# MoE tokens for the next expert: fetched through a table in HBM and transposed, in place of a one-hot matmul

## The diff under test

After the routing, GpSimd works out for each token and each of its two choices the row of its slot in a new HBM table `tokens_by_slot`, and scatters the token's row of `xn` (4 KB) there with four indirect DMAs of 128 rows. A choice that has no slot goes to a spare row of its own. The first 672 rows of the table are set to zero early in the kernel. From turn 0 on ScalarE's queue loads the next expert's 64 or 96 rows into a tile `he` at step 2 of each turn, and TensorE transposes `he` where it multiplied by `pick` before: four transposes of 128x128 for each half in place of eight matmuls. VectorE's `pick_next` is gone; expert 0 is still gathered with one-hot matmuls.

```diff
--- before.py
+++ after.py
@@ -83,7 +83,8 @@
 K_IOTA = K_BEFORE + P
 K_LOWER = K_IOTA + SEQ
 K_KEY = K_LOWER + NE * NE
-K_ALL = K_KEY + NE
+K_SPARE = K_KEY + NE
+K_ALL = K_SPARE + 2 * NB
 
 
 SMALL = P // 2
@@ -97,7 +98,7 @@
 
 
 SHIFT = (NE - len(SMALL_AT)) * (WIDE - SMALL)
-ROWS = (NE - 1) * SMALL + SHIFT
+SPARE = NE * SMALL + SHIFT
 
 
 def first_row(rank):
@@ -127,7 +128,7 @@
 
 def trunk(nc, x, w_in, b_gate, w_q_up, w_kv_up, sinks, w_br_mla, w_br_swa, w_out, dense_w_gate, dense_w_up,
           dense_w_down, w_router, moe_w_in, moe_w_down, g_final, x_turned, gain_columns, consts,
-          mask_rows, out, rows_out):
+          mask_rows, out, by_slot, rows_out):
 
     units = []
     at = {}
@@ -253,11 +254,14 @@
             [o_raw + 8 * UNIT * i for i in range(R // 2)] + [o_o + 8192, o_qT, o_h] + [o_w + 8 * UNIT * i for i in range(S)])]
         o_bg = used[0]
         bg = place("bg", [P, 2, N], F32)
+        he = place("he", [P, D], F32, o_bg)
         gfin = place("gfin", [P, D], F32, o_bg)
         o_sx = used[0]
         sx = place("sx", [P, 2, N], F32)
         rt = place("rt", [P, 4, NB * HEADS * HALF], F32, o_sx)
+        o_pT = used[0]
         pT = place("pT", [P, 2, N], F32)
+        zero = place("zero", [P, D], F32, o_pT)
         cst = place("cst", [P, K_ALL], F32)
         gcol = place("gcol", [P, DEPTH * G_LAYER], F32)
         sk = place("sk", [P, DEPTH, HEADS], F32)
@@ -287,13 +291,12 @@
         flag = place("flag", [P, 1], I32, o_sx + 1504)
         posc = place("posc", [P, NB], F32, o_sx + 1536)
         combc = place("combc", [P, NB], F32, o_sx + 1568)
-        fit, row, turn_pos, row_out, kept, kept_comb, chosen, part = (
+        fit, row, row_in, row_out, kept, kept_comb, chosen, part = (
             place(f"slot_{n}", [P, NB, NE], F32, o_sx + 2048 + 64 * i) for i, n in enumerate(
-                ("fit", "row", "turn_pos", "row_out", "kept", "kept_comb", "chosen", "part")))
+                ("fit", "row", "row_in", "row_out", "kept", "kept_comb", "chosen", "part")))
         row_sum = place("row_sum", [P, NB], F32, o_sx + 2560)
         back_w = place("back_w", [P, 2, NB], F32, o_sx + 2592)
-        next_pos = place("next_pos", [P, NB], F32, o_sx + 2624)
-        is_next = place("is_next", [P, NE], F32, o_sx + 2688)
+        slot_in = place("slot_in", [P, 2, NB], I32, o_sx + 2624)
         slot_out = place("slot_out", [P, 2, NB], I32, o_sx + 2656)
         outdone = place("outdone", [P, NE, NE], F32, o_sx + 2720)
         taken = place("taken", [P, NE, NE], F32, o_sx + 2976)
@@ -378,7 +381,8 @@
         picked, gathered = sem("picked"), sem("gathered")
         he_hi, he_lo = sem("he_hi"), sem("he_lo")
         cw_T, cw_out = sem("cw_T"), sem("cw_out")
-        weighed = sem("weighed")
+        zero_set, zero_landed = sem("zero_set"), sem("zero_landed")
+        weighed, scattered, he_landed = sem("weighed"), sem("scattered"), sem("he_landed")
         rows_landed_out, weights_known, back_landed = sem("rows_out"), sem("weights_known"), sem("back_landed")
         pool_own = sem("pool_own")
 
@@ -395,6 +399,12 @@
 
         def times(e, per):
             return 0 if e is None else e * per
+
+        def spreads(n, e):
+            return 1 if n == 0 else e + 2
+
+        def spreads_here(n, e):
+            return n > 0 or e == NE - 1
 
         def in_main(u):
             return UM <= u < UM + NE * EU
@@ -627,6 +637,11 @@
                     sp.dma_start(xs[:], x[0].rearrange("(b p) d -> p b d", p=P)).then_inc(x_landed, 16)
                 if u == 4:
                     sp.dma_start(cst[:], consts).then_inc(const_landed, 16)
+                if u == 10:
+                    sp.wait_ge(zero_set, 1)
+                    sp.dma_start(by_slot[0:SPARE, :].rearrange("(e p) d -> p e d", p=WIDE),
+                                 zero[:WIDE].unsqueeze(1).broadcast_to([WIDE, SPARE // WIDE, D])
+                                 ).then_inc(zero_landed, 16)
 
             def expert_loads(base, e, which):
 
@@ -840,6 +855,8 @@
                     act.wait_ge(probs_T[l], f + 1)
                     if f >= 2:
                         act.wait_ge(pv_done[l], f - 1)
+                    if l == 0 and f == 0:
+                        act.wait_ge(zero_landed, 16)
                     nc.scalar.activation(pT[:, f % 2, :], T[f % 2][:], ACT.Copy).then_inc(probs_T_out[l], 1)
 
                 def o_high(i):
@@ -1004,6 +1021,10 @@
                         act.wait_ge(oe_dve, e)
                         r, w = first_row(RANK_AT[e - 1]), slots_of(e - 1)
                         act.dma_start(rows_out[r:r + w, :], oe[:w, :]).then_inc(rows_landed_out, 16)
+                    if following and j == 2:
+                        act.wait_ge(scattered, 16 * 2 * NB)
+                        r, w = first_row(RANK_AT[e + 1]), slots_of(e + 1)
+                        act.dma_start(he[:w, :], by_slot[r:r + w, :]).then_inc(he_landed, 16)
                     if j:
                         w = slots_of(e)
                         act.wait_ge(ff_T[1], EG * e + j)
@@ -1509,21 +1530,6 @@
                 nc.vector.tensor_tensor(comb[:], pe8[:], psum8[:].unsqueeze(2).broadcast_to([P, NB, NE]), ALU.mult
                                         ).then_inc(comb_ready, 1)
 
-            def pick_next(e):
-
-                r, w = RANK_AT[e], slots_of(e)
-                done(nc.vector.tensor_scalar(is_next[:], place_of[:], float(r), None, ALU.is_equal))
-                settle()
-                done(nc.vector.tensor_tensor(turn_pos[:], pos[:], is_next[:].unsqueeze(1).broadcast_to([P, NB, NE]),
-                                             ALU.mult))
-                settle()
-                done(nc.vector.tensor_reduce(next_pos[:], turn_pos[:], AX, ALU.add))
-                settle()
-                dve.wait_ge(gathered, 2 * e)
-                for b in range(NB):
-                    nc.vector.tensor_scalar(pick[:, b, :w], cst[:, K_IOTA:K_IOTA + w], next_pos[:, b:b + 1], None,
-                                            ALU.is_equal).then_inc(picked, 1)
-
             def choose(col, chosen_before):
 
                 nc.vector.tensor_copy(posc[:], past[:].rearrange("p b r e -> p b (r e)")[:, :, bass.ds(col, 1)].rearrange(
@@ -1626,8 +1632,6 @@
                         wide_gated(e, j)
                     if e == NE - 1 and 3 <= j < 3 + 2 * NB:
                         add_back((j - 3) // 2, (j - 3) % 2)
-                    if e < NE - 1 and j == 2:
-                        pick_next(e + 1)
                 if e:
                     dve.wait_ge(rows_landed_out, 16 * e)
                 if e == NE - 1:
@@ -2100,7 +2104,7 @@
 
             def gather(i, n, e):
 
-                pe.wait_ge(picked, NB * (n + 1) + NB * e)
+                pe.wait_ge(picked, 2 * spreads(n, e))
                 for kk in range(4):
                     k = 4 * i + kk
                     for b in range(NB):
@@ -2108,15 +2112,12 @@
                                                 pick[:, b], start=b == 0, stop=b == NB - 1)
                 last.then_inc(gathered, 1)
 
-            def gather_next(i, e):
-
-                w = slots_of(e)
-                pe.wait_ge(picked, NB * (e + 1))
+            def turn_tokens(i, e):
+
+                pe.wait_ge(he_landed, 16 * e)
                 for kk in range(4):
                     k = 4 * i + kk
-                    for b in range(NB):
-                        last = nc.tensor.matmul(T[0][:, kk * P:kk * P + w], xn[:, b, k * P:(k + 1) * P], pick[:, b, :w],
-                                                start=b == 0, stop=b == NB - 1)
+                    last = nc.tensor.transpose(T[0][:, kk * P:(kk + 1) * P], he[:, k * P:(k + 1) * P], ident)
                 last.then_inc(gathered, 1)
 
             def spread(b, banks, full):
@@ -2252,7 +2253,7 @@
                         turn_weights(1)
                     if e < NE - 1 and j == EG:
                         pe.wait_ge(he_hi, 8 * (e + 1) + 4)
-                        gather_next(1, e + 1)
+                        turn_tokens(1, e + 1)
                     if j < EG:
                         if j >= 2:
                             pe.wait_ge(ff_ready[1], EG * e + j - 1)
@@ -2260,7 +2261,7 @@
                             small_products(e, u + 1 + 2 * h, h, A[2 + j % 2], False)
                     if e < NE - 1 and j == EG - 1:
                         pe.wait_ge(ff_hi[1], EG * e + EG - 2)
-                        gather_next(0, e + 1)
+                        turn_tokens(0, e + 1)
                     if j:
                         down(e, j)
 
@@ -2376,6 +2377,7 @@
         @block.gpsimd
         def _(pool):
 
+            pool.memset(zero[:], 0.0).then_inc(zero_set, 1)
             pool.wait_ge(x_landed, 16)
             for src, dst in enumerate((qT, kT)):
                 pool.dma_start(dst[QK:AUG], mask_rows[:, src:src + 1, :].broadcast_to([NB, HEADS, SEQ])
@@ -2408,6 +2410,25 @@
                 settle()
 
             pool.wait_ge(routed, 1)
```

(26 more changed lines are left out.)

## The computation

```python
def moe_swiglu(h, w_router, w_gate, w_up, w_down):
    logits = (h @ w_router).astype(jnp.float32)
    top_vals, top_idx = lax.top_k(logits, TOP_K)
    top_w = jax.nn.softmax(top_vals, axis=-1)
    combine = jnp.sum(jax.nn.one_hot(top_idx, N_EXPERTS, dtype=jnp.float32) * top_w[..., None], axis=-2)
    y = jnp.zeros_like(h)
    for e in range(N_EXPERTS):      # w_gate, w_up: 1024 x 3584, w_down: 3584 x 1024, each expert
        y = y + combine[..., e:e + 1] * swiglu(h, w_gate[e], w_up[e], w_down[e])
    return y
```

## Where the time went without the edit

| | |
|---|---|
| time, median of 3 (lowest to highest) | 1377.48 us (1377.33 to 1378.03) |
| the profiled execution: time, span | 1378.03 us, 1376.1 us |
| PE busy | 1356.4 us, 99% of the span |
| VectorE, ScalarE, GpSimd busy | 492.8, 493.9, 12.9 us |
| DMA, whole span | 449.09 MB, 326 GB/s |
| q1 (the weight queue) | 66400 packets, 440.36 MB, 80.2% of 16 engines |
| q10 (ScalarE's queue) | 2016 packets, 4.61 MB, 0.9% |
| weight pairs of the experts | 168 loads of 2048 KB, median 21 us from issue to landing |
| chain that ended last | PE 89%, DVE 4%, DMA 3%, ACT 2% |

### Its profile

How to read it: one execution, slowest core, us unless ns; L and a number is a source line. 1 busy time by engine, 2 the same in 40 slices (tenths; PEclk the granted TensorE clock), 3 DMA queues, 4 the chain that set the end, 5 groups by cost and what they waited for, 6 DMA issues and landing times.

```text
span 1376.1 us, 21520 instructions
## 1 busy us (share of the span) xinstructions
PE 1356.4 (99%) x9290; PEld 721.1 (52%) x9290; DVE 492.8 (36%) x757; ACT 493.9 (36%) x842; POOL 12.9 (1%) x38
## 2 busy tenths in 40 slices
PE   9999999999999999999999999999999999999996
PEld 7887888888898786333333333333333333333332
DVE  5767755555757873111211110211211111111223
ACT  6566453444556564222222222222212222222312
POOL 0000000000000001000000000000000000000100
PEclk9999999999999999999999999999999999999999
DMA  9733555545555269999999999999999999999995
GB/s 346 265 132 122 185 183 184 185 143 192 191 185 167 92 236 410 375 406 374 400 426 425 429 427 426 428 426 427 414 429 427 427 425 429 426 427 409 396 427 230
DMA packets 69395, 449.09 MB, mean 326 GB/s; under 512 B 4776, under 2 KB 10424, under 8 KB 47792
## 3 DMA queue, kind: packets, MB, share of 16 engines
q1 hardware_dynamic: 66400, 440.36, 80.2%
q10 hardware_dynamic: 2016, 4.61, 0.9%
q0 software_dynamic: 880, 2.70, 0.5%
HBM read 444.11 MB, written 3.54 MB: 325 GB/s over the span
## 4 chain that ended last, share of the span: by engine, by line
PE 89%; DVE 4%; DMA 3%; ACT 2%; issue 1%; SPq 0%; ACTq 0%; DVEq 0%
PE A L515 27%; PE DN L515 13%; PE A L510 9%; PE A L504 7%; PE A L506 7%; PE A L505 7%; PE DN L510 5%; DMA pair<-in_moe_w_in 2%; PE T L2118 2%; PE T L2218 2%; PE DN L506 1%; PE DN L504 1%; PE DN L505 1%; DMA xs<-in_x 1%; PE A L1879 1%
## 5 line engine op out<-in xcount | busy, mean ns | idle before, releaser
L515 PE MATMUL A<-pair,heTf 128*32 128x512 f32 x3360 | 372.3, 593 | 0.0
L515 PEld LDWEIGHTS A<-pair,heTf 128*32 128x32 f32 x3360 | 105.8, 110 | 236.7 <-issue 233.2
L479 DVE TENSOR_TENSOR parts<-raw,parts 128x2048 fp32r<-128x2048 f32 (+3 forms) x83 | 179.9, 2174 | 94.4 <-ACT parts L472 94.4
L515 PE MATMUL DN<-pair,aTf 128*32 128x512 f32 x1680 | 186.9, 593 | 0.0
L472 ACT ACTIVATE parts<-raw 128x2048 fp32r<-128x2048 f32 (+3 forms) x83 | 150.8, 1821 | 99.0 <-PE A L506 56.4
L504 PE MATMUL A<-parts,hTh 128*128 128x512 f32 (+2 forms) x448 | 174.1, 389 | 1.5 <-DVE parts L1134 0.9
L506 PE MATMUL A<-parts,hTl 128*128 128x512 f32 (+2 forms) x448 | 169.8, 379 | 0.0
L505 PE MATMUL A<-parts,hTh 128*128 128x512 f32 (+2 forms) x448 | 169.8, 379 | 0.0
L510 PE MATMUL A<-pair,heTf 128*64 128x512 f32 x336 | 153.0, 600 | 4.9 <-DMA pair<-in_moe_w_in 4.9
L1010 ACT ACTIVATE aTf<-T 128x384 f32<-128x384 f32 (+1 forms) x56 | 25.2, 450 | 363.0 <-PE T L2218 363.0
L511 PE MATMUL A<-pair,heTf 128*64 128x512 f32 x336 | 153.0, 600 | 0.0
(11 more groups left out here) (340 smaller groups left out, 1363.0 us busy)
## 6 DMA issues: line engine op xcount, KB each, us to landing
pair<-in_moe_w_in SPq DMA_DIRECT2D x112, 2048.0 KB, 21.0
pair<-in_moe_w_down SPq DMA_DIRECT2D x56, 2048.0 KB, 21.5
raw<-in_w_in SPq DMA_DIRECT2D x22, 1024.0 KB, 5.3
raw<-in_dense_w_down SPq DMA_DIRECT2D x11, 1024.0 KB, 4.8
raw<-in_dense_w_gate SPq DMA_DIRECT2D x10, 1024.0 KB, 5.1
raw<-in_dense_w_up SPq DMA_DIRECT2D x10, 1024.0 KB, 5.0
raw<-in_w_out SPq DMA_DIRECT2D x8, 1024.0 KB, 5.0
raw<-in_w_br_mla SPq DMA_DIRECT2D x4, 1024.0 KB, 5.1
```

Of the source, the lines that this page charges most:

```text
L479: nc.vector.tensor_tensor(lo[:, :n], raw_of(u)[:, :n], hi[:, :n].bitcast(F32), ALU.subtract).then_inc(lo_done, 1)
L515: return nc.tensor.matmul(o[at * QUARTER:(at + 1) * QUARTER], tokens, w, start=start, stop=stop, tile_position=(0, at * QUARTER))
```

## Timing with the edit

Change in run time: +0.7%.

| | before | after |
|---|---|---|
| time, median | 1377.76 us (1377.33 to 1379.92) | 1387.01 us (1386.83 to 1389.23) |
| ratio, 95% interval | | 1.007 [1.0057, 1.0083] |
| the profiled execution: time, span | 1378.03 us, 1376.1 us | 1390.77 us, 1389.0 us |

The kernel became 9 us slower.

What follows compares the result with a forecast made beforehand. The prediction took TensorE and, from the second turn on, the nearly slackless weight stream as the shared bound of the expert stage. Its terms -3 - 3 + 5 summed to about -1 us, giving 1376 us, range 1368 to 1383.

Steps and rivals of the forecast that it cites:

- TensorE shares the bound with the weight stream; most of its saving turns into waits: Expert stage, from the second turn: both set the pace, so most of 21 us less TensorE work becomes waits for weights.
- The saving is worth 6 us: Weight stream: 3 us from buffers free earlier after turn 0, and perhaps 3 us regained before the last turn.
- buffers that come free earlier at the end of turn 0: End of turn 0, where TensorE sets the pace: weight buffers come free 3 us earlier, counted as -3 us.
- the dip in the stream's rate: Before the last turn: the fall from 427 to 407 GB/s is worth 3.7 us, perhaps 3 of it regained.
- The token loads cost their bytes, 4.9 us: Turns 2 to 7: 512 rows of 4 KB, 2.1 MB, join the saturated stream and cost 4.9 us at 427 GB/s.
- if the 4 KB rows and writes cost the stream more than their bytes: Weight stream: one way to end slower, each lost microsecond going to the end; chance of slower 0.28.
- Its 6 us of loss: Weight stream: the size of loss taken for the slower outcome, giving 1382 us; chance of slower 0.28.
- The scatter falls into turn 0's slack, the zeroing into idle DMA engines: Turn 0's slack holds 4.1 MB, enough for the scatter's 2.1 MB; the zeroing falls in a stage with idle DMA engines.

## Afterwards

### Why the prediction was wrong

Predicted were 1376 us, a sum of -1 us from a saving of 6 and a cost of 5; measured were 1387.0 against 1377.8 us. Two terms were off: the cost of the token loads by 6.9 us, which is the main one, and the saving by 3 us. The second was enough to turn the sign: with each token load's bytes spread over 128 partitions, so that the main cause is gone, the kernel took 1380.1 us and the one before, run beside it, 1378.4 (ratio 1.0002 to 1.0022, just clear of noise).

**The main cause.** Each token load goes over 96 or 64 partitions, beside a weight stream that is already full and goes over 128. While it is in flight the 16 KB packets of the weights take 816 to 899 ns (medians, load by load) in place of 611, so a load costs the kernel 2.0 us where its bytes are 0.8 us. Six of the seven fall where the stream sets the pace. With only the first of them left the changed kernel took 1375.2 us; with all seven, at the same bytes but over 128 partitions, 1380.1 us; as it is, 1387.0 us. That splits the six loads' 11.8 us into 4.9 us for bytes and 6.9 us for the partitions. The packets agree: beside these six loads the weight packets took 7.3 us of all 16 engines more than at 611 ns each, and 0.3 us more where the same bytes went over 128 partitions.

**"TensorE shares the bound with the weight stream; most of its saving turns into waits": right.** With the four transposes in place of the one-hot products (of the same rows of `xn` for every expert), and nothing else changed, the kernel took 1375.6 us against 1378.6, so 3.0 of some 19 us were kept. (The prediction had 21 us: it put four transposes at 0.45 us where its nearest row lists 0.60; 0.59 were measured.) TensorE was shown at 100% busy before, but the DMA engines too, at 427 GB/s; a bound shared like this is only seen when the stretches are read for both.

**"The saving is worth 6 us": too high by 3.** 3 us were taken for buffers that come free earlier at the end of turn 0, and 3 more for the dip in the stream's rate from 427 to 407 GB/s ahead of the last turn. The kernel with the transposes alone kept 3.0 us in all, and the two profiled executions show where. Its weight stream gained 1.6 us on that of the kernel before from the end of turn 0 (the first expert), half of the 3, and 1.1 us in turn 4. The dip was regained as forecast: when four pairs of weight tiles were left the stream was 7.0 us ahead. But at the last pair it was 3.7 us ahead: the last four pairs took 24.3 us, where they took 21.2 before and 8.4 MB at 427 GB/s are 20. Why the stream runs out slower there was not measured.

**"The token loads cost their bytes, 4.9 us": the step that failed.** They cost 11.8 us. The bytes were right: over 128 partitions the same amount cost 4.9 us. Left out was what a load over 96 or 64 partitions does to the packets of others. The seven loads alone, put on the kernel before and read by nobody, cost 12.2 us (1390.7 against 1378.6), so the change's own parts (table, scatter, transposes) are not needed for it. The prediction's way to a slower kernel, "if the 4 KB rows and writes cost the stream more than their bytes", named the right term with a wrong reason: rows of 3 and 2 KB over 128 partitions cost no more than their bytes, 128 whole rows of 4 KB left the weight packets at 611 to 615 ns, and stores of 96 rows of 4 KB at 611. Its 6 us of loss came from no row, so that they are close to the 6.9 measured is luck.

**"The scatter falls into turn 0's slack, the zeroing into idle DMA engines": right in that both are free.** The changed kernel with one load left has both, and ScalarE's wait of 11.3 us for the scatter as well, and took 1375.2 us, level with 1375.6 for the kernel that has none of them. In turn 0 the rate rose from 386 to 412 GB/s to carry the scatter. The zeroing went out at 29 us, where the DMA engines were not idle yet (share 1.05 from 30 to 40 us before, 0.76 in the 10 us behind it); the experts' first weight packet still ended at the same time, 486.4 us against 486.5.

**The sum, mended.** -3.0 for TensorE's saving, 0 for zeroing and scatter, +4.9 for bytes, +6.9 for the partitions: +8.8 us, where +9.2 was measured. The 6.9 holds a smaller part that is not the stream's: between the profiled executions with partial loads and with the same bytes over 128 partitions (10.8 us), 9.1 us lie ahead of the last weight packet and 1.7 behind it, where TensorE's granted clock was low (last section).

What in the chip ties the packet times to the partitions was not measured. The Trainium skill's page "DMA: Bandwidth & Descriptors", section "The descriptor swizzle", says that in a transfer over 128 partitions each DMA engine writes one SBUF port of its own. The page "SBUF — State Buffer" of the Trainium skill, section "Door 1: The DMA port swizzle", says that partitions 0 to 63 reach only 8 of the 16 ports. A guess from the two is that over fewer partitions the rows are dealt out otherwise, and that two engines then meet at a port. The runs agree with the guess as far as they go (deep dips with 96 and 64 partitions, none with 128), but the traces do not name the port or engine of a packet, so it stays a guess.

### What to carry to other kernels

Before pricing a small load beside a saturated stream by its bytes, look at the shape it lands in: over 128 partitions it cost its bytes (0.8 us here), over 96 or 64 more than twice as much (2.0 us). Cutting an engine's work pays only to the extent that the stream behind it has room, and then the change's own traffic is charged in full; here a DMA rate of 427 GB/s in stretch after stretch, with 100% busy DMA engines, said so while TensorE too showed 100%. Moving work from TensorE to DMA was moving it onto the fuller of the two.

### What the hardware showed that was not expected

A load of 0.26 to 0.39 MB over 64 or 96 partitions raised the time of nearly all 16 KB weight packets in flight from 611 ns to medians of 816 to 899 ns for some 4 to 7 us, and its own 4 KB packets from 159 to about 200 ns. A store of 96 rows from SBUF did not (611 ns), nor did loads of 128 rows (611 to 616 ns). Put between the weight loads in their own queue, the partial loads cost more, not less: 1395.0 us against 1387.0.

Behind some waits for weights TensorE's granted clock fell for a while. Near the end of the changed kernel, after 6 us of which it was busy for 3.48, its mean granted clock was 0.72 over 6 us, part of it at 1.2 GHz in place of 2.4 (stretches, kernel after):

```profile
1340.00:1346.00 6.00, 3.48 (x16) 0.86 (x12) 1.38 (x2) 0.00 (x0) 0.00 (x0) 1.00 0.98 416
1346.00:1352.00 6.00, 5.23 (x20) 1.72 (x22) 0.68 (x1) 1.08 (x3) 0.00 (x0) 0.72 1.01 427
```

While the stream sets the pace a slower TensorE costs little, but the products behind the last wait count in full. After it the products start 0.85 us apart for a while, and then 0.43 (timeline of TensorE, kernel after):

```profile
1361.43 1.12 PE L520 MATMUL A<-pair,heTf 128*64 128x512 f32 x1 [2.04 <-DMA pair<-in_moe_w_in]
...
1363.19 1.06 PE L520 MATMUL A<-pair,heTf 128*64 128x512 f32 x1
...
1364.05 0.99 PE L520 MATMUL A<-pair,heTf 128*64 128x512 f32 x1
...
1365.85 0.59 PE L520 MATMUL A<-pair,heTf 128*64 128x512 f32 x1
...
1366.28 0.59 PE L520 MATMUL A<-pair,heTf 128*64 128x512 f32 x1
```

Four such steps at 0.85 us are 1.7 us more than at 0.43. From its last weight packet to its end this execution took 18.3 us; with the same bytes over 128 partitions, where the granted clock was 1.00 from 1338 to 1374 us although TensorE waited there too, it took 16.6. So the clock cost about 1.7 us of the profiled execution, and a wait does not always bring it down.
